# Score banks marked free at 2.0 instead of 0.0 in the planner that lays out sparse attention among dense products, in a decoder block on 8 cores

### What is the reference?

```python
h = _rmsnorm(x, norm1_g[l])
proj = h @ w_in[l]                    # q, k, v, q_i, k_i, w_i, u_b, v_b, g_a, g_b
...
# per block of 128 queries:
head_scores = relu(einsum('bqhd,bsd->bqhs', qib, k_idx_f))       # 16 index heads of 64
score = einsum('bqhs,bqh->bqs', head_scores, wib) * idx_scale    # then causal mask
_, sel = lax.top_k(score, n_sel)                                 # 256 keys
logits = einsum('bqhd,bqkhd->bhqk', qb, k_sel) * scale + bias
out = softmax(logits) @ v_sel
...
merged = sigmoid(g_a) * (out_a @ w_proj_a) + sigmoid(g_b) * (out_b @ w_proj_b)
x = x + merged @ w_out
x = x + (silu(h @ w_ffn_gate) * (h @ w_ffn_up)) @ w_ffn_down      # h = rmsnorm(x)
```

### What was edited?

The five banks 3 to 7 begin the attention's plan with the time 2.0 instead of 0.0. Nothing else is edited; all instructions, their shapes and their semaphores stay. What changes is the order, the bank of many products and the engine of some relus. (The added line moves every later line number up by one: 1344 is 1345 in the changed kernel.)

```diff
 RELU_LEAN = 1.0
 BIS_AHEAD = 1.5
+QI_READ = 2.0
...
         self.t = {'PE': 0.0, 'ACT': 0.0, 'DVE': 0.0}
-        self.pool = {b: 0.0 for b in (3, 4, 5, 6, 7)}
+        self.pool = {b: QI_READ for b in (3, 4, 5, 6, 7)}
```

### What did one profiled run look like?

One profiled execution on the slowest core, in us unless ns is written; L12 is line 12 of the kernel. 1 busy time (PEld: TensorE's weight loads), 2 busy tenths in 40 slices (PEclk: granted clock), 3 DMA queues, 4 the chain that ended last, 5 costly groups with the idle time before them and its releaser, 6 DMA issues.

```text
span 2015.3 us, 32698 instructions; the slowest of 8 cores (2005.4 to 2015.3 us)
## 1 busy us (share of the span) xinstructions
PE 1964.7 (97%) x11814; PEld 1037.4 (51%) x11814; DVE 1007.9 (50%) x1788; ACT 635.7 (32%) x1130; POOL 133.0 (7%) x254
## 2 busy tenths in 40 slices
PE   5999999999999999999999999999999999999999
PEld 4895444334445555854458854444444444444444
DVE  2532212678788876026552465533554355533553
ACT  3643564879676653240000521100111001100110
POOL 0010001010000000000000000000000000000000
PEclk9999999999999999999999999999999999999999
DMA  8651238654344455943998344345443444435445
GB/s 192 184 109 23 43 90 133 120 105 81 89 116 105 106 131 133 223 76 49 248 227 212 71 84 84 74 81 97 79 90 63 86 88 92 80 71 102 73 89 179
DMA packets 77820, 220.62 MB, mean 109 GB/s; under 512 B 15376, under 2 KB 18080, under 8 KB 73440
## 3 DMA queue, kind: packets, MB, share of 16 engines
q0 software_dynamic: 36000, 137.37, 38.9%
q1 hardware_dynamic: 41488, 81.11, 12.4%
q10 hardware_dynamic: 176, 0.04, 0.0%
HBM read 327.26 MB, written 29.88 MB: 177 GB/s over the span
## 4 chain that ended last, share of the span: by engine, by line
PE 91%; DMA 4%; ACT 2%; DVE 2%; issue 1%; POOL 0%; ACTq 0%; DVEq 0%; POOLq 0%; SPq 0%
PE ps L1344 42%; PE ps L1366 25%; PE ps L1379 15%; PE ps L1439 2%; DMA arena<-w_in 2%; PE ps L1484 2%; PE ps L1470 2%; PE ps L1451 1%; PE ps L1411 1%; DMA gscr<-arena 1%; DMA arena<-w_out 1%; DVE arena L1735 1%; PE ps L1395 1%; ACT arena L1535 1%; DMA arena<-escr 0%
## 5 line engine op out<-in xcount | busy, mean ns | idle before, releaser
L1344 PE MATMUL ps<-arena 128*128 128x512 bf16 (+3 forms) x5568 | 987.9, 332 | 16.6 <-DMA arena<-w_in 9.5
L1344 PEld LDWEIGHTS ps<-arena 128*128 128x128 bf16 (+2 forms) x5568 | 532.2, 98 | 373.5 <-issue 48.0
L1366 PE MATMUL ps<-arena 128*128 128x512 f16 x2352 | 508.5, 379 | 1.2 <-DVE arena L2000 1.2
L1366 PEld LDWEIGHTS ps<-arena 128*128 128x128 f16 x2352 | 230.0, 98 | 278.9 <-issue 1.6
L1379 PE MATMUL ps<-arena 128*128 128x512 bf16 x1408 | 304.5, 379 | 1.8 <-DVE arena L2049 1.8
L1379 PEld LDWEIGHTS ps<-arena 128*128 128x128 bf16 x1408 | 137.7, 98 | 168.1 <-issue 2.3
L2056 DVE TENSOR_TENSOR arena<-arena,ps 128x512 f32<-128x512 f32 x128 | 87.1, 686 | 212.3 <-PE ps L1379 212.3
L1840 DVE TENSOR_SCALAR_CACHE_REDUCE arena<-arena 128x2048 bf16<-128x2048 f32 (+6 forms) x112 | 172.6, 1541 | 5.6 <-DVE arena L1843 0.5
L1597 ACT ACTIVATE arena<-ps,arena 128x512 bf16<-128x512 f32 (+1 forms) x272 | 159.9, 661 | 25.7 <-PE ps L1439 24.2
L1694 ACT ACTIVATE arena<-arena 128x512 f32<-128x512 f32 x63 | 39.7, 630 | 272.8 <-DVE arena L2026 150.6
L1681 ACT ACTIVATE arena<-ps 128x512 f32<-128x512 f32 x42 | 25.1, 598 | 316.0 <-PE ps L1366 316.0
(11 more groups left out here) (145 smaller groups left out, 1283.5 us busy)
## 6 DMA issues: line engine op xcount, KB each, us to landing
arena<-w_in POOLq DMA_DIRECT2D x96, 512.0 KB, 8.7
arena<-w_gate POOLq DMA_DIRECT2D x44, 512.0 KB, 7.5
arena<-w_up POOLq DMA_DIRECT2D x44, 512.0 KB, 10.1
arena<-x_perm SPq DMA_DIRECT2D x16, 1024.0 KB, 7.0
gscr<-arena SPq DMA_DIRECT2D x64, 256.0 KB, 3.8
arena<-gscr SPq DMA_DIRECT2D x64, 256.0 KB, 8.4
arena<-w_down POOLq DMA_DIRECT2D x16, 1024.0 KB, 8.3
arena<-x_perm SPq DMA_DIRECT2D x32, 256.0 KB, 15.4
```

The costliest lines, as they stand in the source:

```text
L1344: ins = e.matmul(out, lhs(c), rhs(c), start=(c == 0), stop=(c == u.mms - 1))
L1366: ins = e.matmul(psb[u.bank], lhs[:, c, :], rhs[:, c, :], start=(first and c == 0), stop=(c == 7), skip_group_check=not first)
```

### How long did it take before?

| | us |
|---|---|
| median of 3 executions | 2020.07 (2019.82 to 2340.07) |
| profiled execution, whole time | 2016.94 |
| profiled execution, span of the slowest core (core 3) | 2015.3 |
| spans of the 8 cores | 2005.4 to 2015.3 |
| TensorE busy on core 3 | 1964.7 |
| VectorE / ScalarE busy on core 3 | 1007.9 / 635.7 |
| attention on core 3, first score to last output transpose | about 336 to 799 |

### Faster or slower?

The changed kernel took 2025.16 us (median of 5) against 2019.82 for the kernel before on the same chip. By the medians that is 5.3 us more. The forecast was 2023, with a range of 2010 to 2036. So the sum was near; three of its terms were not, as will be seen.

The account below looks back on a forecast made before the run. TensorE, busy 97% of the span, was taken as the bound, with 12.4 us idle in the attention. Terms 0.8 + 0.7 + 1.7 - 1.0 - 2.7 + 3.8 gave +3.3 us, so 2023.4 against the median; range 2010 to 2036.

Parts of the forecast that it names:

- Switches: TensorE's order in the attention: eight more changes between kinds of product, 0.10 us a burst, +0.8 us.
- Start: Attention start: dense pieces first make one 2.28 us wait for weights, +0.7 us, and lose clock, +1.7 us.
- End of tile 7: TensorE's wait behind a tanh held up by a store becomes 2.6 us against 3.6, -1.0 us.
- End of tile 6: About 5 us more work between table load and mask transposes removes TensorE's wait for the table, -2.7 us.
- Tanh behind the copy: At five tile ends TensorE waits for a tanh behind ScalarE's output copy, 1.05 to 1.4 us each, +3.8 us.
- The signs it named: Right: particular waits and 11 to 17 us idle; wrong: weights before 335.4, store wait over 5 us, repeated relu waits.
- The bounds: The forecast's own limits, from its terms' low and high values: 2016 to 2031 us.
- smoother tile ends: Rival: tile ends lose all their waits and the clock loss behind tile 7, -8.4 us, 2012; chance 0.22.
- an unmoved time: Rival: weights decide the start, tile ends give and take, no clock loss; within 1.5 us of 2020; chance 0.16.
- fall at every end: Rival: new waits at six tile ends lower the clock, five more falls of 1.7, +8.5 us, 2032; chance 0.12.
- hold up TensorE again and again: Rival: ScalarE falls behind in the attention, TensorE waits 0.6 us for banks in 76 sums, 2065; chance 0.03.

Follow-up runs that it names:

- second profile: A profile of the changed kernel run again with no edit, on the chip of its variants; mean span 2019.0 us, +8.4 against the kernel before.
- a_tanh_first: Changed kernel with ScalarE's tanh ahead of the output copy at the ends of tiles 6, 5, 4, 3, 0 and 2; mean span 2014.1 us.
- a_table_late: Changed kernel with the table load at the end of tile 7 behind the following gate tanh store on SyncE's queue; mean span 2013.7 us.
- a_weights_late: Changed kernel with loads of weight blocks 28 to 31 held until the gate tanh store beside each has landed; mean span 2016.1 us.

### Why the prediction came out as it did

- **Switches, +0.8**: not seen by themselves. The waits and the clock alone already give the whole difference, and TensorE's busy time rose by 0.2. No run prices them alone.
- **Start, +0.7 and +1.7**: too dear. It was worked out from core 3. But before, four of the eight cores had waited for no weights at all, only 1.1 us for the index copy, and could gain from the new order; on cores 1, 5 and 6 the clock was low already. In the mean of the cores the waits stayed at 2.0 us (3.0 in the second profile) and the clock loss at 0.9 (1.9). Undoing the new start gave 0.4 us in one kernel and 2.0 in another. The forecast single wait of 2 to 3.5 us came on three cores of eight, and none for the index copy on any; at the start it lay between 0 and 3.9, and core 0 waited 1.3 for the next block, which was costed at nothing. That a wait of 2.28 us would cost clock was right: in the profiles of this order, 12 matmuls behind a wait of up to 1.94 us took 2.75 us, and behind one of 2.01 or more 4.0 to 5.3, with one exception at 2.91.
- **End of tile 7, -1.0**: this term failed. Its mechanism was right (the tanh behind a store behind the table, bounds 0.4 to 4.8), its size and sign were not: 4.7 us in the mean in place of 2.6, and 3.4 to 5.8 on the cores, above the upper bound on four of them. Before, the mean was 2.1 and not core 3's 3.2. So it is +2.6. The low clock behind it, "I leave as it is", went from 2.1 to 3.3 us in that window: another +1.2. I had taken the middle of the bounds as nothing favoured an end; but the store of 8.0 us that gave the lower end had been asked for 4.4 us behind the table, and here it followed at 0.4 us and took 9.6 to 12.1.
- **End of tile 6, -2.7**: the wait went as forecast, but it was 1.7 in the mean of the cores and 2.7 on core 3.
- **Tanh behind the copy, +3.8**: right in place and nearly in size. The waits at the five ends were 0.9 us at four and 1.2 at tile 6, less than the 1.05 to 1.4 taken; with a sixth of 0.7 elsewhere they make +3.4 in the table, and a_tanh_first got 4.9 back.
- **Not in the sum**: the relus behind the tanh behind the store beside block 30 (2.0 of the 3.1 us in the table), a q.k product behind a relu (1.0), a dense piece behind VectorE (0.6). Together they are 3.1 more than before.
- **The signs it named**: of the right ones, the missing waits for the index copy and the table and the short ones for the tanh came. Of the wrong ones two came as well: a tanh waited 6.43 us for a store, and on the cores 0, 3 and 6 the weights had landed before 335.4. The idle time of 11 to 17 us held on core 3 (13.6), not on core 5 (19.4).
- **The bounds**: the forecast's own terms add up to 2029.5 at the upper end, not 2031, and to 2017 or more at the lower, not 2016. Nothing hangs on it.

The sum of +3.3 was about half of the measured 6, and less than half of the 8.4 in the mean span. The start stood too high by about 2, tile 7 with its clock and the unforeseen waits too low by some 8, tile 6 too low by 1. It was by luck, with misses on both sides, that the sum came near. Of the rivals, smoother tile ends and an unmoved time are refuted. The clock did not fall at every end, only at tile 7 and the start (nothing lost from 600 to 820), and ScalarE did not hold up TensorE again and again: the waits for relus were 3.1 us in all.

The Trainium skill (DMA: Bandwidth & Descriptors, "Issuing engines are not separate DMA queues") says that transfers from different issuing engines run on the same DMA engines and interleave. The runs agree: this store took 11.6 us on core 5 with the table ahead on its own queue and a weight block on GpSimd's, 4.8 with the block held back. The same page ("Queues, rings and completion order") has each DMA engine take turns between the queues it has work for. It would be tempting to conclude that the table, being on the store's own queue, is what the store waits out, and that the block only slows both. The runs do not show such a ranking: with the table alone in front the store took less (4.8 to 5.6) than with the block alone beside it (6.0 to 7.7). That a_table_late recovered more time than a_weights_late is due at least in part to the new wait of 2.3 to 4.5 us that the latter made.

### What carries over to other kernels?

Where a single buffer is emptied by a store, look for the large load that is issued right ahead of that store on the same queue. Try it behind, if its user can spare the time: in the changed kernel this gained 5.3 us and cost a wait of at most 0.6, while in the kernel before the table was due at once, the wait for it rose by 1.3 us and nothing was gained. When a planner writes the order, one changed time moves every such meeting of transfers; so compare the places and not the parameter. Take cost terms from the mean of the cores: the core picked here, the slowest of one execution, had the largest waits at tile 7 and tile 6, and the gain from removing them was overrated by it.

### What did the runs show of the hardware?

- A store of 256 KB took 4.8 to 5.6 us right behind the 768 KB table (a_weights_late), 6.0 to 7.7 beside a 1 MB weight block (a_table_late), 9.6 to 12.1 with both (changed kernel); the median of all 64 stores of core 5 is 3.2.
- On core 5 a wait of 5.5 us was followed by a loss of 2.6 us more through the clock. In the mean of the cores, removing 3.1 us of idle time from 520 to 560 removed 2.7 us of clock loss with it. Waits of 0.7 to 1.2 us, six of them in 200 us, cost no clock (1.00 from 600 to 820).
- How long TensorE waits for the first weights varies from core to core by nearly as much as the change is worth: 0 to 5.0 us in the runs that start dense.
